# Where the normalised row tiles are transposed at each LayerNorm of a two-block transformer kernel

**Profile.** The page is one execution under the profiler, slowest core; times in us unless marked ns, Lnnn a source line. Parts: engine busy times, 40 slices in busy tenths (PEclk is TensorE's granted clock), DMA queues, the critical chain, the costliest instruction groups (busy, mean ns, idle before and its releaser), DMA issues.

```text
span 1818.1 us, 27390 instructions
## 1 busy us (share of the span) xinstructions
PE 1775.5 (98%) x11539; PEld 1471.4 (81%) x11539; DVE 1014.5 (56%) x1456; ACT 645.9 (36%) x1005; POOL 95.1 (5%) x136
## 2 busy tenths in 40 slices
PE   7999999999999999999999999999999999999998
PEld 7878978988888889888986888888888767777766
DVE  4567246544446455454734755556555585556684
ACT  4332342322324333223234132332433553334552
POOL 3101001000000001000100100000001000011000
PEclk9999999999999999999999999999999999999999
DMA  8413402533333323323331254444331422111512
GB/s 270 134 48 120 135 12 93 159 97 98 99 93 110 99 81 117 115 93 116 105 105 56 93 188 151 139 150 128 125 103 35 148 59 72 48 37 43 172 43 82
DMA packets 145690, 189.67 MB, mean 104 GB/s; under 512 B 7736, under 2 KB 95028, under 8 KB 144800
## 3 DMA queue, kind: packets, MB, share of 16 engines
q1 hardware_dynamic: 139664, 169.37, 30.2%
q0 software_dynamic: 3488, 10.07, 1.6%
q10 hardware_dynamic: 2416, 8.48, 1.3%
HBM read 181.58 MB, written 6.30 MB: 103 GB/s over the span
## 4 chain that ended last, share of the span: by engine, by line
PE 88%; DVE 6%; ACT 2%; issue 2%; DMA 1%; POOL 1%; ACTq 0%; DVEq 0%
PE ps L324 26%; PE ps L326 25%; PE ps L325 25%; PE ps L934 2%; PE ps L910 2%; DVE WL L308 1%; PE ps L2117 1%; DMA RAW<-ab_w_in 1%; PE ps L511 1%; PE ps L2137 1%; PE ps L2131 1%; ACT WH L298 1%; PE ps L2254 1%; POOL SM L650 0%; DMA BIG<-mem 0%
## 5 line engine op out<-in xcount | busy, mean ns | idle before, releaser
L308 DVE TENSOR_TENSOR WL<-RAW,WH 128x1024 fp32r<-128x1024 f32 x289 | 349.7, 1223 | 496.6 <-ACT WH L298 494.9
L324 PE MATMUL ps<-XH,WH 128*128 128x512 f32 (+1 forms) x1416 | 525.2, 371 | 5.6 <-DVE XL L524 3.5
L326 PE MATMUL ps<-XH,WL 128*128 128x512 f32 (+1 forms) x1416 | 519.4, 367 | 0.0
L325 PE MATMUL ps<-XL,WH 128*128 128x512 f32 (+1 forms) x1416 | 519.2, 367 | 0.0
L298 ACT ACTIVATE WH<-RAW 128x1024 fp32r<-128x1024 f32 x289 | 301.9, 1058 | 591.5 <-PE ps L326 562.8
L324 PE MATMUL ps<-WH,XH 128*128 128x512 f32 x784 | 313.7, 400 | 3.9 <-issue 1.8
L324 PEld LDWEIGHTS ps<-XH,WH 128*128 128x128 f32 x1416 | 268.3, 190 | 54.1 <-issue 6.7
L326 PE MATMUL ps<-WH,XL 128*128 128x512 f32 x784 | 306.4, 391 | 0.0
L325 PE MATMUL ps<-WL,XH 128*128 128x512 f32 x784 | 306.2, 391 | 0.0
L326 PEld LDWEIGHTS ps<-XH,WL 128*128 128x128 f32 x1416 | 268.3, 189 | 43.7
L325 PEld LDWEIGHTS ps<-XL,WH 128*128 128x128 f32 x1416 | 268.5, 190 | 41.3
(11 more groups left out here) (349 smaller groups left out, 1759.0 us busy)
## 6 DMA issues: line engine op xcount, KB each, us to landing
RAW<-ffn_w_up SPq DMA_DIRECT2D x176, 256.0 KB, 3.2
RAW<-ffn_w_down SPq DMA_DIRECT2D x44, 512.0 KB, 3.7
RAW<-w_in SPq DMA_DIRECT2D x33, 512.0 KB, 3.9
RAW<-xa_wkv SPq DMA_DIRECT2D x32, 512.0 KB, 4.2
RAW<-c_w_in SPq DMA_DIRECT2D x24, 512.0 KB, 3.8
LATE<-w_ada SPq DMA_DIRECT2D x24, 512.0 KB, 4.8
RAW<-xa_wq SPq DMA_DIRECT2D x16, 512.0 KB, 5.6
RAW<-xa_wo SPq DMA_DIRECT2D x16, 512.0 KB, 3.7
```

The source lines that it names most:

```text
L308: e.tensor_tensor(wl[:, :, 0:w], raw(i)[:, :, 0:w], wh[:, :, 0:w].bitcast(F), ALU.subtract).then_inc(*w_lo.up(i))
L324: e.matmul(o, lh, rh, start=start, stop=False)
L325: e.matmul(o, lh, rl, start=False, stop=False)
L326: return e.matmul(o, ll, rh, start=False, stop=stop)
```

**Timings so far.**

| what | us |
|---|---|
| median of 3 runs | 1818.18 (1814.39 to 1818.59) |
| the profiled execution, its own time | 1819.87 |
| span of the profiled execution | 1818.1 |
| TensorE busy | 1775.5 (98%) |
| VectorE busy | 1014.5 (56%) |
| ScalarE busy | 645.9 (36%) |
| GpSimd busy | 95.1 (5%) |

**Computes.**

```python
for layer in range(2):
    mix = mixer_ab(x, ...) if layer == 0 else mixer_c(x, ...)      # ends in y @ w_out
    x = layer_norm(alpha * x + mix, ln_mix_g[layer], ln_mix_b[layer])
    x = layer_norm(alpha * x + cross_attend(x, mem, wq, wkv, wo), ln_xa_g[layer], ln_xa_b[layer])
    x = layer_norm(alpha * x + (gelu(conv(x @ up_g)) * (x @ up_a)) @ w_down, ln_ffn_g[layer], ln_ffn_b[layer])
x = second_block(x, ...)       # adaptive RMS norm, x @ w_in, RWKV-7, banded attention, y @ w_out

def layer_norm(x, g, b):
    mu = mean(x); var = mean((x - mu) ** 2)
    return (x - mu) * rsqrt(var + 1e-5) * g + b
```

**Modification.** The turn of row 0 moves nowhere. The turn of row 1 goes from behind row 3's products to the middle of them, behind the second of the four chunks. The turns of rows 2 and 3 go from between the two halves of the next product into half 0, behind its first and its third chunk. On VectorE the split of row 1 goes between the two steps of row 2's norm, and the weights' low halves, which were made four in a row ahead of row 3's norm, are made one at a time: ahead of row 3's norm, between its steps, and behind it; the fourth of them comes in the next stage. ScalarE makes one weight high half ahead of row 1's split.

```diff
@@ gemm_late: next product, two token halves
         for half in range(2):
-            if half:
-                for t in (2, 3):
-                    e.wait_ge(*ln_v.at((turned, t)))
-                    turn_pe(e, turned, t)
-                if fill:
-                    fill()
+            if half and fill:
+                fill()
...
+                if half == 0 and c in (0, 2):
+                    t = 2 + c // 2
+                    e.wait_ge(*ln_v.at((turned, t)))
+                    turn_pe(e, turned, t)
@@ gemm_n: output product, by row tiles
             for t in range(nt):
                 for c in range(cut, nc4):
                     part(c, t)
-                if t >= 2:
-                    final(t - 2)
+                    if (t, c) in ((2, nc4 - 1), (3, cut + 1)):
+                        final(t - 2)
@@ norm_dve is cut in two: norm_g_dve (statistics, subtract, times g), norm_b_dve (times rstd, plus b)
@@ rows_ln_act (in out_ln_act; for FFN 0 with i = first + 7)
         turn_act(e, n, 0)
+        hi_to(e, i + 1 + NH)
         turn_act(e, n, 1)
         hi_to(e, i + 4 + NH)
@@ rows_ln_dve (in out_ln_dve; for FFN 0 with i = first + 7)
         for t in range(4):
-            if t >= 2:
-                turn_dve(e, n, t - 2)
+            if t == 2:
+                turn_dve(e, n, 0)
             if t == 3:
-                lo_to(e, first[(*n, 1)] + 4 + NH)
+                lo_to(e, i + 1 + NH)
             ln_in_dve(e, (*n, 1), 1, t)
-            norm_dve(e, XR[:, t, :], n, t, 2, GB[:, 0:1024], GB[:, 1024:2048], gb_in.at(n))
+            norm_g_dve(e, XR[:, t, :], n, t, 2, g, gb_in.at(n))
+            if t == 2:
+                turn_dve(e, n, 1)
+            if t == 3:
+                lo_to(e, i + 2 + NH)
+            norm_b_dve(e, XR[:, t, :], n, t, b)
+        lo_to(e, i + 3 + NH)
```

More of the change, by code:

```diff
@@ L635, in norm_dve, with norm_g_dve @@
     def norm_dve(e, x, n, t, nstat, g, b, loaded):
+        norm_g_dve(e, x, n, t, nstat, g, loaded)
+        norm_b_dve(e, x, n, t, b)
+    def norm_g_dve(e, x, n, t, nstat, g, loaded):
         e.wait_ge(*latest["V"])
@@ L642, in norm_dve, with norm_b_dve @@
                                op1=ALU.mult).then_inc(*ln_v.up((n, t, "g")))
+    def norm_b_dve(e, x, n, t, b):
         e.wait_ge(*ln_v.at((n, t, "g")))
@@ L672, in out_ln_act, with rows_ln_act @@
         hi_to(e, first[(*n, 0)] + 4 + NH)
+        rows_ln_act(e, n, first[(*n, 1)])
+    def rows_ln_act(e, n, i):
         turn_act(e, n, 0)
+        hi_to(e, i + 1 + NH)
         turn_act(e, n, 1)
-        hi_to(e, first[(*n, 1)] + 4 + NH)
+        hi_to(e, i + 4 + NH)
     def out_ln_dve(e, n):
@@ L680, in out_ln_dve, with rows_ln_dve @@
             ln_in_dve(e, (*n, 0), 0, t)
+        rows_ln_dve(e, n, first[(*n, 1)])
+    def rows_ln_dve(e, n, i):
+        g, b = GB[:, 0:1024], GB[:, 1024:2048]
         for t in range(4):
-            if t >= 2:
-                turn_dve(e, n, t - 2)
+            if t == 2:
+                turn_dve(e, n, 0)
             if t == 3:
-                lo_to(e, first[(*n, 1)] + 4 + NH)
+                lo_to(e, i + 1 + NH)
             ln_in_dve(e, (*n, 1), 1, t)
-            norm_dve(e, XR[:, t, :], n, t, 2, GB[:, 0:1024], GB[:, 1024:2048], gb_in.at(n))
+            norm_g_dve(e, XR[:, t, :], n, t, 2, g, gb_in.at(n))
[5 more added lines that the diff above has]
+        lo_to(e, i + 3 + NH)
     uT, vt = big(0, 2048, 4), big(2048, 2048, 4)
@@ L1246, in down_act @@
         if l == 0:
-            turn_act(e, n, 0)
-            turn_act(e, n, 1)
+            rows_ln_act(e, n, first[(*n, 1)] + 7)
         else:
@@ L1274, in down_dve @@
         h_lo(e, l, 1, 10)
+        if l == 0:
+            rows_ln_dve(e, n, first[(*n, 1)] + 7)
+            return
         for t in range(4):
[L1276 to L1279, removed]
             ln_in_dve(e, (*n, 1), 1, t)
             norm_dve(e, XR[:, t, :], n, t, 2, GB[:, 0:1024], GB[:, 1024:2048], gb_in.at(n))
-            if l == 1 and t == 0:
+            if t == 0:
                 e.wait_ge(*ada_v.at(("mod", 5)))
@@ L1285, in down_dve @@
                                        op0=ALU.add, op1=ALU.mult).then_inc(*rms_v.up("s1"))
[L1286 to L1289, removed]
+        bias_dve(e, 2)
+        bias_dve(e, 3)
+        e.wait_ge(*rms_g.at(3))
         lo_to(e, min(first[(*n, 1)] + 11 + NH, n_in2 + 1))
```

**Forecast.** TensorE was taken to bound the kernel, so moved turns pay only where it idles. Gains of 3.5 us at the fifth seam and 1.4 at the others, less 0.8, gave about 4 us: 1814.2 us, range 1811.0 to 1818.0.

**Effect.** Change in run time: -0.36%.

| | before | after |
|---|---|---|
| median | 1818.84 us (20 runs, 1814.39 to 1822.53) | 1811.17 us (20 runs, 1807.71 to 1816.12) |
| ratio, 95% interval | | 0.9964 [0.9956, 0.9973] |
| span of the profiled execution | 1818.1 us | 1811.5 us |

The account below looks back on a forecast made before the run.

Parts of the forecast that it names:

- within 0.3%: Whole kernel: the outcome of a time within 0.3%, chance 0.81, beside 0.14 for faster and 0.05 for slower.
- The bound: Whole span: waits for a turned tile's low half total 4.9 us, so at most near 5 us, 0.27%, comes back.
- The place of the gain: Fifth seam: no small product hides the split there; nearly all of its two waits, 1.63 and 1.90 us, comes back.
- The fifth seam: Half 0 starts near 1033.2 instead of 1034.81, half 1 near 1046.7 instead of 1050.23: 3.5 us gained.
- The other four seams: Some tenths gained each, 1.4 us in all, less 0.8 for cutting sixteen transposes into two runs of eight.
- The weight halves: VectorE, fifth seam: with two of four low halves ahead, row 3's norm ends near 1040.6, before its turn near 1042.6.
- The other side named: Inside half 0, five seams: waits for a weight low half and row 3's norm cost 11.6 us: 1826; slower had 0.05.

**Why the prediction was right in its mechanism and its place, and short in its size.**

In what follows a turn is the transposing of one of the four row tiles on TensorE, its split the making of its high and low half on ScalarE and VectorE (the weights are split the same way, chunk by chunk), and a seam the place where a LayerNorm's output is turned and feeds the next product, which takes rows 0 and 1 as half 0 and rows 2 and 3 as half 1. A seam is measured from row 0's first transpose to the first product behind half 1.

The forecast was 1814.2 us, within 1811.0 to 1818.0; the median came to 1811.17, and the ratio of 0.9964 is 6.5 us (4.9 to 8.0) where 4 were forecast. That the median lies inside the range, 0.17 us from its edge, is in part luck: the median of the kernel before was 1818.18 from 3 runs, 1818.84 from 20 and 1819.66 from 25. The likeliest outcome was named as "within 0.3%" (0.81); the ratio's centre lies 0.06% beyond it, and its interval spans the bound.

**Main cause.** TensorE had stood still at the five seams for the split of a turned row tile, and for a weight low half that VectorE made behind such a split; the moved turns put other products there and let VectorE begin sooner. Measured from start to start the five seams shrank by 0.39, 0.77, 0.78, 0.39 and 4.05 us, 6.39 in all, where the profiled spans differ by 6.6 us. With row 1's turn alone moved the seams gave 3.20 us, with those of rows 2 and 3 alone 3.76, with all three and the weight halves as before 6.16. Repeated runs bear the traces out: compared at the same granted clock, those kernels took 3.0, 3.4 and 6.1 us less than the one before and the whole change 6.2 us less, each to about 0.5 us.

**The bound: broken.** The forecast held that near 5 us was the most the change could give back, as the row of waits for a turned tile's low half came to 4.9 us. The seams gave 6.39 us, for that row undercounts short stalls and leaves out those for weight low halves.

**The place of the gain: held.** The forecast put most of it at the fifth seam, which has no small products to hide a split, and so it was: 4.05 us.

**The fifth seam, forecast 3.5 us, measured 4.05.** The mechanism held at each point: half 0 starts without a wait, and row 3's norm ends at 1038.0 us, before its turn at 1039.72. The sizes were short. Half 0 began 1.77 us sooner behind row 0's turn (7.23 instead of 9.00) where 1.6 were forecast. Half 1 began 13.25 us behind half 0 where 13.5 were forecast and 15.42 passed before, as the turn was mis-sized: I took about 1 us each from the length of its row (1.04), but the product behind a turn starts 0.79 us after it begins and the next one 0.20 instead of 0.12 us later, so a turn inside half 0 costs 0.87 us. The last 0.1 us lies in half 1 (11.62 us before, 11.52 after), whose first products had followed more slowly behind the old stall. Two of the forecast's sums do not come out of their own terms, and nothing hangs on it: row 3's norm by 1044.5 less two low halves of 1.16 us and one split of 1.28 is 1040.9, not 1040.6 (measured 1040.8, on the scale of the kernel before), and three quarters of 2.9 us with one turn of 1 us are 9.7, not 9.5 (measured 9.5, with the shorter turn).

**The other four seams, forecast 1.4 - 0.8 = 0.6 us, measured 2.34.** This is the step that failed, in three ways. The 1.4 us of waits were not all at seams: 0.6 of them belong to the input tile at the kernel's start. The rows of waits count too little: behind a transpose the stall was 0.44 us where they show 0.19, and stalls of 0.28 and 0.23 us behind 256-column products, for a weight low half that VectorE made behind row 1's split, are in no row at all. And the cost set against it, cutting one run of sixteen transposes into two of eight, is not there: two turns of eight cost 2 x 0.87 = 1.74 us, and one run of sixteen without its stall 1.75 (1.64 from the first transpose to the last, 0.03 to the product, 0.08 at the product behind).

**The weight halves.** I held that row 3's norm ends in time because only two of the low halves that VectorE makes for the coming weights stand ahead of it, not four. That is so: with the four in one run and all turns moved, the norm ended near 1040.8 us for a turn due near 1039.9, and the fifth seam took 0.95 us longer. But it is a small thing, for the same spreading makes half 0 wait for its first low half at the first and fourth seams, which costs 0.36 us at each. Net it gives 0.23 us of 6.39 in the traces, too little for the times of whole kernels to show (0.9960 without it, 0.9964 with it).

**The other side named, 1826 us from waits for weight low halves.** It did not come about here, but the waits are real: with the weight halves one at a time and no turn moved, four seams grew by about 1 us each and the kernel took 1822.49 us, by the ratio 1.0016 [1.0000, 1.0032] of the kernel before it, and 4.3 us more when both are compared at the same granted clock.

**What to carry to other kernels.**

On a pipelined engine, measure a stall from start to start against the usual spacing. The idle time in a row begins at the modelled end of the instruction before, so many short waits behind short instructions are worth more than the row of waits says; here 3.9 us less in the row of waits went with 6.4 us at the seams. When work is spread between the steps of a chain on a second engine, look up which product asks first for each piece: the same spreading that frees the chain (0.95 us) delayed the first weight chunk elsewhere (0.36 us, twice). And test the parts alone and together: the two turn moves sum to 6.96 us apart and give 6.16 together. Nearly all that is lost is at the fifth seam (1.89 and 1.99 apart, 3.10 together), where moving both brings TensorE 1.8 us sooner to a norm that is not ready.

**What the runs showed of the hardware.**

Eight transposes of 128 columns in f32 hold TensorE for 0.79 us (one each 0.11 us), though the record of each is 0.27 us long. The Trainium skill's "TensorE: Matmul & The Clock Gate", section "Part 4: PE-mode transpose", gives about 275 ns for one 128x128 transpose inside a kernel, beside a bf16 figure for one in isolation. The trace agrees with that as a length (0.27 us), and shows that it is not the spacing in a run.

The stretch behind the fifth seam differs between traces with no change to its instructions: 756.2 us before, 756.5 after, and 749.3 with the weight halves alone. Span and mean granted clock, before and then with the weight halves alone:

```profile
core 0: 1818.1 us, clock 0.993
```
```profile
core 0: 1814.7 us, clock 0.998
```

In the latter TensorE was granted its lower level (1.2 instead of 2.4 GHz) for 6.8 us of the span, against 24.3 us before; 17.5 us less of half speed is worth at most half of that in time and fits a stretch 6.9 us shorter, and the span came out 3.4 us shorter although its seams are 4.0 us longer. The trace after the change has 23.9 us of it, nearly as before, so the pair compares cleanly. With the turns of rows 2 and 3 alone it was 14.1 us and the stretch took 752.4 us, which is why that single span (1810.8) is shorter than its seams explain.

The same shows in the repeated runs, each of which has its mean granted clock on record. Within each kernel a clock lower by 0.001 went with a time longer by about 1.5 us. The eight runs with the turns of rows 2 and 3 alone had 0.9960 on average and the 25 runs of the kernel before 0.9940, which is worth about 3 us of the 6.4 by which their mean times differ. Brought to one clock with this slope, the mean times differ from that of the kernel before (its 25 runs taken beside the experiments) by these amounts, an estimate from 79 runs in all, each to about 0.5 us:

| kernel | seams, us | runs at one clock, us |
|---|---|---|
| after | -6.39 | -6.2 |
| row 1's turn alone | -3.20 | -3.0 |
| turns of rows 2, 3 alone | -3.76 | -3.4 |
| all turns, halves in one run | -6.16 | -6.1 |
| weight halves alone | +4.00 | +4.3 |

What sets the number of such low stretches was not tested.
